# Memory's transposed copy in its own tiles: half of layer one's value product and three of four key units of layer two are multiplied elsewhere

## The edit

Memory's transposed copy stays in `xth` and `xtl` through layer one. The pooled input, the attention's inputs of layer one and the dense input go to `hn_hi` and `hn_lo` (views `hnh`, `hnl`), and the hidden values of the dense step to `xt_hi` and `xt_lo`, once the memory's copy is no longer read. The value product of layer one is cut in two halves of two units: v0a before the pool product (banks 4, 5), v0b after it (banks 6, 7). Three of the four key units of layer two move into layer one, each with its two copies into `buf_k`: k1a between scores and softmax transposes, k1b after o0, k1c after the first dense step's gate and up units. k1d, v1 and the second turn of the memory stay. The stream of weights is laid out anew to match; its bytes are the same. Layer one's attention input is turned into banks 0 to 3 in place of 4 to 7. In both layers the scores of head h wait for as many copied chunks of q as that head needs, where all heads waited for all 8. `clear_y` now stands behind `turn_hidden` in the first dense step.

```diff
-for _name, _n in (("k0", 4), ("v0", 4), ("pool", 1), ("q0", 4), ("o0", 4), ("ffn", PER_FFN), ("pw1", 8), ("k1", 4),
+for _name, _n in (("k0", 4), ("v0a", 2), ("pool", 1), ("v0b", 2), ("q0", 4), ("k1a", 1), ("o0", 4), ("k1b", 1), ("ffn", 4),
+                  ("k1c", 1), ("ffn_rest", PER_FFN - 4), ("pw1", 8), ("k1d", 1),
                   ("v1", 4), ("pw2", 4), ("q1", 4), ("o1", 4), ("moe", E * PER_FFN)):
...
+            def half_values_out(name, n, bank0):
+
+                act.wait_ge(s_used, U[name] + 2)
+                for b in range(NB):
+                    nc.scalar.copy(buf_v[:, b, n * NT:n * NT + NT], ps[:, bank0 + b, :]).then_inc(s_vc, 1)
+
+            def key_pair_out(name, c0, bank0):
+
+                act.wait_ge(s_used, U[name] + 1)
+                for c in range(2):
+                    nc.scalar.copy(buf_k[:, c0 + c, :], ps[:, bank0 + c, 0:S]).then_inc(s_kc, 1)
+
             def attention(layer):
                 n0 = U[f"q{layer}"]
+                high = (hnh, xth)[layer]
+                ahead(n0 + (1, SPLIT)[layer])
+                chunks_out(f"xa{layer}", f"xa{layer}", (0, 4)[layer], high)
                 ahead(n0 + SPLIT)
-                chunks_out(f"xa{layer}", f"xa{layer}")
                 statistics(f"xa{layer}", res, tok_b, f"mix{layer}")
                 chan_result(chan_a, s_qc, n0)
...
+                if layer == 0:
+                    key_pair_out("k1a", 0, 0)
                 for h in range(0, HEADS, 2):
                     act.wait_ge(s_pt, HEADS * layer + h + 1)
                     nc.scalar.copy(buf_c[:, h * 2 * S:(h + 1) * 2 * S], ps[:, 4 + h, :]).then_inc(s_pte, 1)
                 for c in range(NC):
                     act.wait_ge(s_ov, NC * layer + (c | 1) + 1)
-                    nc.scalar.copy(xth[:, c, :], turned(4, c)).then_inc(s_xth, 1)
...
             chan_result(buf_k, s_kc, U["k0"], mixer_input)
-            values_out(U["v0"], pooled_high)
-            ahead(U["pool"] + 1 + SPLIT)
+            pooled_high()
+            ahead(U["v0a"] + 1 + SPLIT)
+            half_values_out("v0a", 0, 4)
+            ahead(U["pool"] + SPLIT)
             statistics("post_mix0", tok_b, tok_a, made=(s_pb, 2))
+            ahead(U["v0b"] + SPLIT)
+            half_values_out("v0b", 1, 6)
             attention(0)
 
 
+            key_pair_out("k1b", 2, 4)
+            chunks_out("ffn0", "ffn0", 0, hnh)
             ahead(U["ffn"] + SPLIT)
-            chunks_out("ffn0", "ffn0", 0)
             statistics("ffn0", res, tok_b, "xa0")
             act.wait_ge(s_inv, STAT["ffn0"] + 1)
...
+                if first and dense:
+                    for k in (3, 4):
+                        split_hi(act, plus(u0, k))
+                    hidden_silu(j, sems[0], sems[1], nb, bank, u0)
+                    for k in (5, 6):
+                        split_hi(act, plus(u0, k))
+                    return (j, par, sems[1], sems[2], dst, src)
...
-            u0 = unit(U["ffn"])
-            hidden_hi(*step(0, 0, u0, True, True))
+            first_hidden = step(0, 0, unit(U["ffn"]), True, True)
+            key_pair_out("k1c", 4, 0)
+            hidden_hi(*first_hidden)
...
             diagonals(0, DIAGS)
-            chan_result(buf_k, s_kc, U["k1"])
+            ahead(U["k1d"] + 1 + SPLIT)
+            key_pair_out("k1d", 6, 4)
...
+                high, low = ((hnh, hnl), (xth, xtl))[layer]
+                ahead(n0 + (1, SPLIT)[layer])
+                chunks_rest(f"xa{layer}", f"xa{layer}", (0, 4)[layer], high, low)
                 ahead(n0 + SPLIT)
-                chunks_rest(f"xa{layer}", f"xa{layer}")
                 root_inverse(f"xa{layer}")
...
-            ahead(U["pool"] + 2)
+            ahead(U["v0a"] + 2)
             for c in range(NC):
                 dve.wait_ge(s_xth, NC * XT["pooled"] + c + 1)
-                nc.vector.tensor_tensor(xtl[:, c, :], pooled(c), xth[:, c, :].bitcast(F32), ALU.subtract
+                nc.vector.tensor_tensor(hnl[:, c, :], pooled(c), hnh[:, c, :].bitcast(F32), ALU.subtract
                                         ).then_inc(s_xtl, 1)
...
-            for n in range(U["k1"] + SPLIT, U["pw2"]):
+            for n in range(U["k1d"] + SPLIT, U["pw2"]):
                 taps(TAPS_KV)
                 ahead(n + 1)
             taps(TAPS * len(GROUPS))
...
+            def half_values(n0, bank0):
+
+                for half in range(2):
+                    q, r = unit(n0 + half)
+                    wait_low(pe, (q, r))
+                    for k in range(4):
+                        kk, o = 4 * half + k, slice(k * NT, (k + 1) * NT)
+                        for b in range(NB):
+                            t = slice(b * P, (b + 1) * P)
+                            mm = three(ps[:, bank0 + b, :], xth[:, kk, t], xtl[:, kk, t], w_hi[:, r % SPLIT, o],
+                                       w_lo[:, r % SPLIT, o], kk == 0, kk == NC - 1, False)
+                    mm.then_inc(s_used, 1)
...
-                turn(f"xa{layer}", res)
-                chan_product(U[f"q{layer}"], s_qc, NC * layer, f"xa{layer}")
-                pe.wait_ge(s_qc, NC * (layer + 1))
+                high, low = ((hnh, hnl), (xth, xtl))[layer]
+                turn(f"xa{layer}", res, (0, 4)[layer])
+                if layer == 0:
+                    pe.wait_ge(s_vc, 4)
+                chan_product(U[f"q{layer}"], s_qc, NC * layer, f"xa{layer}", None, high, low)
                 pe.wait_ge(s_kc, NC * (layer + 1))
                 for h in range(HEADS):
+                    pe.wait_ge(s_qc, NC * layer + HEADS + h + 1)
                     for b in range(NB):
                         for d in range(2):
                             mm = nc.tensor.matmul(ps[:, 4 + h, b * S:(b + 1) * S], chan_a[:, 2 * h + d, b * P:(b + 1) * P],
                                                   buf_k[:, 2 * h + d, :], start=d == 0, stop=d == 1)
                     mm.then_inc(s_sc, 1)
+                if layer == 0:
+                    chan_unit(U["k1a"], (0, 1))
                 for h in range(HEADS):
                     pe.wait_ge(s_pn, NC * layer + NB * (h + 1))
                     for m in range(2):
@@ -1308,16 +1364,18 @@
                             mm = nc.tensor.matmul(turned(4, 2 * h + d), buf_v[:, m, (2 * h + d) * P:(2 * h + d + 1) * P],
                                                   buf_c[:, (2 * h + m) * S:(2 * h + m + 1) * S], start=m == 0, stop=m == 1)
                         mm.then_inc(s_ov, 1)
-                tok_product(U[f"o{layer}"], f"o{layer}")
+                if layer == 0:
+                    pe.wait_ge(s_kc, NC + 2)
+                tok_product(U[f"o{layer}"], f"o{layer}", high, low)
 
             pe.wait_ge(s_const, 2)
             turn("mem", tok_b)
             chan_product(U["k0"], s_kc, 0, "mem", lambda: turn("mix0", res, 0))
+            pe.wait_ge(s_kc, 6)
+            half_values(U["v0a"], 4)
+
+            have_xt("pooled")
             pe.wait_ge(s_f0, NC)
-            tok_product(U["v0"])
-
-            have_xt("pooled")
-            pe.wait_ge(s_vc, 4)
             q, r = unit(U["pool"])
             wait_low(pe, (q, r))
             for b in range(NB):
@@ -1325,10 +1383,13 @@
                     for k in range(2):
                         c, o = 2 * g + k, slice((2 * g + k) * S, (2 * g + k + 1) * S)
                         t = slice(b * P, (b + 1) * P)
-                        mm = three(y_tok[:, b, g * S:(g + 1) * S], xth[:, c, t], xtl[:, c, t], w_hi[:, r % SPLIT, o],
+                        mm = three(y_tok[:, b, g * S:(g + 1) * S], hnh[:, c, t], hnl[:, c, t], w_hi[:, r % SPLIT, o],
                                    w_lo[:, r % SPLIT, o], k == 0, k == 1, False)
             mm.then_inc(s_used, 1)
+            pe.wait_ge(s_kc, NC)
+            half_values(U["v0b"], 6)
             attention(0)
+            chan_unit(U["k1b"], (4, 5))
...
             turn("ffn0", res, 0)
-            u0 = unit(U["ffn"])
-            step(0, 0, u0, True, True, XT["ffn0"])
+            pe.wait_ge(s_kc, NC + 4)
+            step(0, 0, unit(U["ffn"]), True, True, XT["ffn0"])
+            chan_unit(U["k1c"], (0, 1))
+            turn_hidden(0, True)
             pe.wait_ge(s_init, 1)
+            pe.wait_ge(s_kc, NC + 6)
...
             clear_y(range(4))
-            turn_hidden(0, True)
...
-            chan_product(U["k1"], s_kc, NC, "mem_again")
+            chan_unit(U["k1d"], (4, 5), XT["mem_again"])
             tok_product(U["v1"])
```

More of the change, by code:

```diff
@@ L962, in step @@
                 late = (j, sems[2], sems[3], dst, src, high)
+                if first and dense:
+                    for k in (3, 4):
+                        split_lo(dve, plus(u0, k))
+                    hidden_mul(j, sems[0], sems[1], nb, bank, plus(u0, 2))
+                    for k in (5, 6):
+                        split_lo(dve, plus(u0, k))
+                    return late
                 if first:
@@ L980, in step @@
                 split_lo(dve, plus(u0, 7), early)
```

(12 more changed lines are left out.)

57 lines of the change are left out of this document (29 added, 28 removed).

## What the kernel has to compute

```python
mem_n = rms_norm(mem, mem_norm_g)                     # 256 memory tokens, the same for both layers
for i in range(2):
    hn = rms_norm(x, mix_pre_g[i])
    y = pool_mixer(hn, ...) if i == 0 else conv_module(hn, ...)
    x = x + rms_norm(y, mix_post_g[i])
    h = rms_norm(x, xa_pre_g[i])
    q, kv = h @ wq[i], mem_n @ wkv[i]                 # keys: 1024 columns, values: 1024 columns
    p = softmax(q k^T / 16) per head (4 heads of 256)
    x = x + rms_norm((p v) @ wo[i], xa_post_g[i])
    hn = rms_norm(x, ffn_pre_g[i])
    y = swiglu(hn) if i == 0 else top-2-of-8 expert swiglu(hn)
    x = x + rms_norm(y, ffn_post_g[i])
```

## Baseline

| | |
|---|---|
| median of 3 runs | 1696.77 us (1695.66 to 1697.21) |
| profiled execution | 1697.16 us, its span 1695.4 us |
| mean granted TensorE clock | 0.963 of full |
| TensorE busy (matmul) | 1580.1 us, 93% of the span |
| VectorE busy | 1298.6 us, 77% |
| ScalarE busy | 1072.7 us, 63% |
| HBM read | 458.44 MB |

### One profiled run, no edit

How to read it: one execution, slowest core, us unless ns; L and a number is a source line. 1 busy time by engine, 2 the same in 40 slices (tenths; PEclk the granted TensorE clock), 3 DMA queues, 4 the chain that set the end, 5 groups by cost and what they waited for, 6 DMA issues and landing times.

```text
span 1695.4 us, 21920 instructions
## 1 busy us (share of the span) xinstructions
PE 1580.1 (93%) x7654; PEld 1332.8 (79%) x7654; DVE 1298.6 (77%) x1531; ACT 1072.7 (63%) x1376; POOL 55.1 (3%) x91
## 2 busy tenths in 40 slices
PE   7788999997999789599999999999999999999996
PEld 7687788886998577488888788888788888888884
DVE  5645445545699654589999999999999999999996
ACT  5444443434446443377777777877777777778774
POOL 1000000000000000002100000000000000000100
PEclk9889899999999889799999999999999999999998
DMA  9442355553532242499799999999999999999992
GB/s 365 161 162 87 124 199 176 189 189 127 223 125 75 91 146 111 175 330 380 267 375 391 366 372 381 368 375 382 371 369 378 370 380 378 375 373 378 399 392 97
DMA packets 66731, 465.02 MB, mean 274 GB/s; under 512 B 7392, under 2 KB 7536, under 8 KB 12528
## 3 DMA queue, kind: packets, MB, share of 16 engines
q1 hardware_dynamic: 62160, 447.98, 69.7%
q0 software_dynamic: 4240, 15.21, 2.3%
q10 hardware_dynamic: 272, 1.05, 0.2%
HBM read 458.44 MB, written 5.78 MB: 274 GB/s over the span
## 4 chain that ended last, share of the span: by engine, by line
PE 56%; issue 35%; DVE 6%; POOL 1%; ACT 1%; DMA 0%; POOLq 0%; DVEq 0%; ACTq 0%
PE ps L307 53%; DVE buf_b L1023 2%; PE ps L1381 1%; DVE w_lo L291 1%; PE ps L1237 0%; POOL stat L398 0%; PE ps L1485 0%; POOL row L368 0%; PE ps L1445 0%; ACT w_hi L284 0%; DVE buf_c L940 0%; POOL stat L395 0%; DMA buf_c<-x_rows,slot_row 0%; DVE buf_b L901 0%; PE ps L1477 0%
## 5 line engine op out<-in xcount | busy, mean ns | idle before, releaser
L291 DVE TENSOR_TENSOR w_lo<-raw,w_hi 128x1024 fp32r<-128x1024 f32 x838 | 982.2, 1221 | 235.2 <-ACT w_hi L284 234.6
L284 ACT ACTIVATE w_hi<-raw 128x1024 fp32r<-128x1024 f32 x838 | 842.6, 1055 | 378.3 <-PE ps L307 370.3
L307 PE MATMUL ps<-w_hi,xt_hi 128*128 128x512 f32 x1744 | 691.6, 397 | 14.3 <-DVE xt_lo L1055 5.9
L307 PE MATMUL ps<-w_lo,xt_hi 128*128 128x512 f32 x1744 | 683.2, 392 | 0.0
L307 PE MATMUL ps<-w_hi,xt_lo 128*128 128x512 f32 x1744 | 682.3, 391 | 0.0
L307 PEld LDWEIGHTS ps<-w_hi,xt_hi 128*128 128x128 f32 x1744 | 331.5, 190 | 84.0 <-issue 13.4
L307 PEld LDWEIGHTS ps<-w_lo,xt_hi 128*128 128x128 f32 x1744 | 331.0, 190 | 69.5
L307 PEld LDWEIGHTS ps<-w_hi,xt_lo 128*128 128x128 f32 x1744 | 331.8, 190 | 65.7
L307 PE MATMUL ps<-xt_hi,w_hi 128*128 128x256 f32 x384 | 112.4, 293 | 6.2 <-DVE xt_lo L809 6.2
L307 PE MATMUL ps<-xt_lo,w_hi 128*128 128x256 f32 x384 | 111.4, 290 | 0.0
L307 PE MATMUL ps<-xt_hi,w_lo 128*128 128x256 f32 x384 | 111.3, 290 | 0.0
(11 more groups left out here) (214 smaller groups left out, 818.0 us busy)
## 6 DMA issues: line engine op xcount, KB each, us to landing
raw<-stream SPq DMA_DIRECT2D x419, 1024.0 KB, 7.0
row<-rows POOLq DMA_DIRECT2D x10, 512.0 KB, 4.8
y_rows<-buf_b POOLq DMA_DIRECT2D x7, 512.0 KB, 9.4
buf_b<-mem SPq DMA_DIRECT2D x1, 1024.0 KB, 5.1
res<-x SPq DMA_DIRECT2D x1, 1024.0 KB, 17.2
buf_c<-mem SPq DMA_DIRECT2D x1, 1024.0 KB, 5.1
buf_a<-stream SPq DMA_DIRECT2D x1, 1024.0 KB, 7.0
buf_v<-stream SPq DMA_DIRECT2D x1, 1024.0 KB, 8.9
```

Source lines behind the costliest of these rows:

```text
L284: nc.scalar.activation(w_hi[:, r % SPLIT, o], source(u, early)[:, o], ACT.Copy).then_inc(s_hi, 1)
L291: ins = nc.vector.tensor_tensor(w_lo[:, r % SPLIT, o], source(u, early)[:, o], w_hi[:, r % SPLIT, o].bitcast(F32), ALU.subtract)
L307: mm = nc.tensor.matmul(out_ap, lhs, rhs, start=start and i == 0, stop=stop and i == 2)
```

## Expected

TensorE, busy 93% of the span, was taken as the bound, with VectorE deciding in layer two's convolution. The terms summed to 26.9 us off 1697.16, giving 1670.3 or 1670 us, range 1663 to 1682.

## On the chip

The edit saved 1.7% of the run time.

The median went from 1696.22 us (1691.04 to 1697.21) to 1666.6 us (1664.96 to 1668.05), a ratio of 0.9831 [0.9808, 0.9855]: faster, and inside the range of 1663 to 1682, by 3.4 us under the forecast. The profiled execution took 1664.96 us, 32.2 less than the 1697.16 from which the sum was made; the sum said 26.9. By the medians the gain is 29.6 us.

A forecast was written before the change was run, and what follows sets the result against it.

The forecast's parts named there:

- Part 1: Layer one, start of v0 to q0: v0b behind the pool product covers the norm chain wholly; 16.1 us gained.
- The seams: Rival: splits of units pool, v0b or q0 come late, 2.3 us each; 1680 to 1686 us, chance 0.14.
- Part 2: Layer one's q0 and scores: 1.3 us gained in q0 by the clock, 0.5 to the value product, k1a absorbed.
- Part 3: k1b and the dense gate and up units: 0.9 us lost before the units, 2.0 us gained in them.
- Part 4: k1c before the loop's next step: 4.0 us lost, 3.0 us gained because that step stays at full clock.
- Part 5: Layer two's convolution: three key units leave, but VectorE is the bound and sheds only their rests; 6.9 us gained.
- Part 6: Layer two's scores: the 2.68 us wait goes, the clock may fall among the transposes; 2.0 us taken between 2.7 and -0.7.
- The slow clock: Rival: the clock stays low where it was counted up; about 8 us less gain, 1678 us, chance 0.15.
- no change at all: Rival: turn and chain wait for v0b through a semaphore count in common, so no change; chance 0.02.
- the convolution bound by PE: Rival: PE bounds layer two's convolution, gain there 17.3 us and not 6.9; total 1660 us, chance 0.05.
- The slower case: Rival: the fillers are exposed beyond layer one's holes; 10.4 us more, 1708 us, chance 0.03.

The follow-up runs named there:

- pool_last: Changed kernel with both halves of the values multiplied before the pool product, its own tiles kept; 1676.48 us, 0.9886.
- combined_busy: Changed kernel with twelve taps moved to PE, two VectorE rests moved behind the norm's mean subtraction, and unread matmuls in holes, 62 of them in six other holes; 1648.91 us.
- keys_back: Changed kernel with all three moved key units back in layer two's convolution; tiles, halved values and per-head score waits stay; 1668.35 us, 0.9838.
- k1c_back: Changed kernel with only the third key unit, k1c, back in layer two beside the fourth; 1664.17 us, 0.9817.
- clear_first: Changed kernel with k1c back in layer two and the clearing of the sum's banks ahead of the hidden transposes again; 1665.05 us, 0.9813.
- heads_on_pe: Changed kernel with the first six taps of channel chunks 4 and 5 summed by 12 more matmuls on PE instead of VectorE; 1661.56 us, 0.9796.
- rests_later: Changed kernel with two of VectorE's three unit rests moved from ahead of the layer norm to behind its subtraction of the mean; 1664.99 us, 0.9813.
- changed_again: The changed kernel run once more with no edit; 1666.88 us, 0.9826.
- kept_busy: Changed kernel with 42 unread matmuls in PE's holes around the convolution's layer norm (22, 8 and 12); 1662.25 us, 0.9797.
- all_q: Changed kernel with the scores of every head waiting for all eight chunks of q again, in both layers; 1676.32 us, 0.9885.

## Afterwards

### Why the prediction was right or wrong

**Part 1**, right in mechanism and nearly in size: pool_last shows that the cover is worth 9.9 us. What missed is the term "Turn to first q matmul stays at 91.90 - 87.55 = 4.35 us". It took 75.12 - 71.93 = 3.19. The clock isn't the reason: with the clock at full the same way takes 569.82 - 565.48 = 4.34 us in combined_busy. VectorE's chain is. It writes `res` in two halves, then makes a unit's rest, then the rests that q0 waits for. VectorE's timelines, before and after:

```profile
86.21 2.48 DVE L827 SCALAR_TENSOR_TENSOR res<-buf_c,stat,res 128x1024 f32<-128x1024 f32 x2 [0.93 <-POOL stat L398]
```

```profile
69.42 2.48 DVE L858 SCALAR_TENSOR_TENSOR res<-buf_c,stat,res 128x1024 f32<-128x1024 f32 x2 [0.93 <-POOL stat L401]
```

From the end of `res` to q0 it is 91.90 - 88.69 = 3.21 us before and 75.12 - 71.90 = 3.22 after. Where PE stood waiting, its turn began on the first half, 1.1 us before `res` was whole, and the 4.35 us held these 1.1; behind v0b it began when `res` was whole. The prediction had `res` ready "at 70.1 and 71.3" and could have counted from there. The rest of the term (61.02 and 71.93 against 60.5 and 71.5) lies within about half a microsecond. The seams held: PE waited for no `w_lo` or `w_hi` there.

**Part 2** said 1.3 and 0.5 and was 1.8 (q0 in 98.35 - 75.12 = 23.2 us) and 0.7 (15.1 to 14.4), with the value product close to the forecast. But the view "k1a's 5.8 us absorbed" misled: 3.6 us went with the wait and the scores' half clock, and k1a then cost 2.9, as keys_back shows. The balance was right, its parts weren't apart.

**Part 3** carried the same fault: it added k1b's 5.8 and a turn of 4.35 as if PE set the pace. VectorE's chain did: `res` was whole 0.4 us after the turn had begun (145.16 + 2.48 = 147.64), and the units began 3.20 us later, at 150.84, so the turn took 3.64 and the loss of 0.9 was none. The four units' 2.0 came as told.

**Part 4**: 4.0 lost, 2.7 of 3.0 given back. The cause was named rightly, the shorter hole between clearing and step, but booked as k1c's: k1c_back keeps the clock without k1c, clear_first loses it with the order turned. The order of clearing and transposes brings it (worth 1.6 us by clear_first), which no run tried alone on the kernel before, and k1c costs 4.0 here for 3.3 there.

**Part 5**: the bound was named rightly (k1c_back, heads_on_pe). Forecast 6.9 us, got 7.9, since VectorE's idle time also fell from 2.6 to 1.5 us: the first key unit was done sooner, at a clock that rose earlier. That microsecond is luck: up to there rests_later and changed_again are the same kernel, and VectorE waits 2.8 and 1.7 us in them. A microsecond went again where the sum had nothing: PE's hole before the fifth sum leaves the squares' sum at half clock (6.58 us), so pw2 starts 1.0 later behind the norm. kept_busy shows that price directly. The sentence that PE owes its sums "under VectorE's three splits" held, with 2.9 us of room (537.58 - 530.89 - 3.78); rests_later used them up.

**Part 6** is the largest miss of a single term: 2.0 us forecast, 3.6 measured from scores to values (15.1 to 11.5), and 1.7 from q1 itself. The step that failed is "PE then has a sparse stretch of about 5 us with only the transposes, and the clock may fall". It didn't fall there: the granted clock is 1.00 from 609.8 to 621.3 us. And the upper bound of 2.7 counted the wait alone; behind it the scores had run partly at half clock, 8.86 us for 7.07, so 1.8 more came back, less 0.9 that the transposes now wait longer. The nearest row, layer one's transposes, had spoken for a clock that stays up, and the forecast took it only by half. all_q, in which 3.6 us go again there, confirms the term.

**Left out of the sum**: 1.1 us between pw2 and q1 and q1's 1.7, all clock. changed_again shows that such terms move by 1.5 us between executions of one kernel. The clock's phase may have favoured the profiled execution, which is 1.6 us below its median. One reading of the prediction is inexact, without effect on the sum: the last slice of the earlier trace rows shows a clock of 8 tenths too, so not all slices below full lie in the first 720 us.

**The rivals**. The slow clock (1678) didn't come, nor the seams (1680 to 1686), nor no change at all; the convolution bound by PE (1660) fell with k1c_back and with VectorE's rows. The slower case, fillers that lie beyond the holes, was wrong for v0b and near the truth for the keys: the three units cost 5.0 us in layer one and brought 7.1 in layer two. Measured by keys_back, the keys' move is worth 1.75 us of the change, and the intervals can't tell whether it is there at all.

**Still open**: the kernel with k1b alone moved, by the rows the only one of the three that costs nothing where it went, was not run. keys_back's stages differ by 7.1 - 5.0 = 2.1 us and its median by 1.75, which agree within the spread.

### What to carry to other kernels

Work that is moved into a hole is worth what it frees where it came from, not its own length: ask which engine bounds the place it leaves, for the same three units were worth 1.75 us beside a bound VectorE and 10.2 beside a bound TensorE. A wait narrowed to what its consumer needs, one line, was worth as much here as a restructured stage. A length read from one engine's timeline holds in a new place only if that engine set it: the turn's 4.35 us were VectorE's chain, counted from a start that the hole had made early. And look for the second price of each hole, the work at half clock behind it.

### What the runs showed of the hardware that was not expected

- Work that nobody reads makes the kernel faster: 42 matmuls in three holes took 4.4 us off, 62 more in six other holes took 4.7 off, and the mean granted clock rose from 0.975 to 0.995 in the fastest kernel.
- A hole of 1.34 or 1.53 us behind the clearing left the clock full in twelve traces; with 2.45 us behind 8 transposes it was 0.72 over 178 to 184 us in clear_first and 0.54 over 198.0 to 205.4 us in the kernel before. Two neighbouring groups of matmuls of 1.1 us each, swapped, decide it.
- One and the same kernel has its half-clock stretches at other places in another execution, 31 or 44 matmuls in the same 6 us; over all its executions the kernel before took between 1690.25 and 1699.04 us. A reading of single microseconds needs the stretch, not the median alone.
